# Keeping the weights that one token block uses in f32, in their slots, in a fused retention, scan, memory and expert layer

**Profiler page.** How to read it: one execution, slowest core, us unless ns; L and a number is a source line. 1 busy time by engine, 2 the same in 40 slices (tenths; PEclk the granted TensorE clock), 3 DMA queues, 4 the chain that set the end, 5 groups by cost and what they waited for, 6 DMA issues and landing times.

```text
span 707.4 us, 6697 instructions; the slowest of 8 cores (701.9 to 707.4 us)
## 1 busy us (share of the span) xinstructions
PE 542.9 (77%) x2029; PEld 283.8 (40%) x2050; DVE 475.7 (67%) x1157; ACT 215.9 (31%) x449; POOL 305.3 (43%) x268
## 2 busy tenths in 40 slices
PE   2987979999949988987784955876875775767764
PEld 1445547655526544883232322332332332323321
DVE  5956798888997766636849549459368467386444
ACT  5744317445618353123202112121111112021112
POOL 2871846766755952333362422422432432433300
PEclk9997989999969899998897886876888987898999
DMA  8980600845584599999999999999999999999992
GB/s 251 320 269 22 215 24 15 266 118 165 162 235 120 142 318 304 293 338 341 339 340 341 331 332 343 343 339 341 324 340 345 337 340 326 342 343 340 345 326 88
DMA packets 44946, 190.33 MB, mean 269 GB/s; under 512 B 4720, under 2 KB 4976, under 8 KB 28272
## 3 DMA queue, kind: packets, MB, share of 16 engines
q0 software_dynamic: 18432, 134.23, 55.8%
q1 hardware_dynamic: 25904, 54.95, 25.5%
q10 hardware_dynamic: 576, 0.74, 0.5%
HBM read 189.38 MB, written 0.52 MB: 268 GB/s over the span
## 4 chain that ended last, share of the span: by engine, by line
PE 29%; DMA 27%; DVE 23%; issue 9%; POOL 7%; ACT 4%; POOLq 0%; SPq 0%; DVEq 0%; ACTq 0%
DMA rows<-in_experts,idx 24%; PE main L881 10%; PE main L1065 4%; PE main L850 4%; PE main L849 4%; PE main L848 4%; DVE w L1152 3%; DVE junk L1520 3%; ACT w L702 1%; POOL w L567 1%; DMA stage<-in_weights 1%; DVE match L1506 1%; DVE match L1507 1%; DMA con<-in_con 1%; DVE chosen L1508 1%
## 5 line engine op out<-in xcount | busy, mean ns | idle before, releaser
L881 PE MATMUL main<-rows,diag 128*128 128x512 f32 x512 | 270.6, 692 | 108.8 <-ACT diag L660 108.8
L632 POOL DMA_INDIRECT rows<-in_experts,idx x128 | 137.3, 1073 | 250.3 <-PE main L881 210.1
L1520 DVE CUSTOM_DVE_ANT_0 junk<-rows,x_expert 128x1024 f32<-128x1024 f32 x128 | 153.9, 1224 | 126.8 <-DMA rows<-in_experts,idx 126.5
L881 PEld LDWEIGHTS main<-rows,diag 128*128 128x128 f32 x512 | 111.6, 223 | 267.1 <-issue 134.6
L848 PE MATMUL main<-w,x_split 128*128 128x512 bf16 (+1 forms) x246 | 90.1, 366 | 16.8 <-DVE w L1152 13.3
L850 PE MATMUL main<-w,x_split 128*128 128x512 bf16 (+1 forms) x254 | 93.1, 367 | 0.4
L849 PE MATMUL main<-w,x_split 128*128 128x512 bf16 (+1 forms) x249 | 91.7, 368 | 0.9 <-issue 0.5
L822 ACT ACTIVATE gel<-hid 128x4 f32<-128x4 f32 (+2 forms) x37 | 7.6, 205 | 248.5 <-DVE hid L1520 248.5
L1152 DVE TENSOR_TENSOR w<-stage,w 128x512 bf16<-128x512 f32 x36 | 38.5, 1091 | 14.7 <-ACT w L702 14.0
L567 POOL TENSOR_TENSOR w<-stage,w 128x512 bf16<-128x512 f32 x26 | 36.5, 1417 | 27.3 <-ACT w L702 27.2
L660 ACT ACTIVATE diag<-con,fac 128x128 f32<-128x128 f32 x128 | 41.4, 391 | 8.5 <-DVE fac L1117 8.1
(11 more groups left out here) (330 smaller groups left out, 677.7 us busy)
## 6 DMA issues: line engine op xcount, KB each, us to landing
stage<-in_weights SPq DMA_DIRECT2D x62, 256.0 KB, 5.4
late_stage<-in_weights SPq DMA_DIRECT2D x54, 256.0 KB, 4.4
wq<-in_weights SPq DMA_DIRECT2D x4, 2048.0 KB, 20.7
x_turned<-in_x_turned SPq DMA_DIRECT2D x8, 512.0 KB, 6.5
x_rows<-in_x_rows SPq DMA_DIRECT2D x8, 512.0 KB, 8.1
more_stage<-in_weights SPq DMA_DIRECT2D x12, 256.0 KB, 9.2
rows<-in_experts,idx POOLq DMA_INDIRECT x128, 21.9
mem_t<-in_mem_turned SPq DMA_DIRECT2D x1, 1024.0 KB, 16.6
```

What stands on the lines that cost most here:

```text
L632: pool.indirect_dma_start(buf[n % NBUF][:, :], None, ins["experts"], bass.IndirectOffsetOnAxis(idx[:, n:n + 1], 0)).then_inc(got[n % NBUF] ...
L881: mm = pe.matmul(sum_ps[j][:, :], diag[:, n % 8, :], buf[n % NBUF][:, D + j * HALF:D + (j + 1) * HALF], start=n == 0, stop=n == SLOTS - 1)
L1520: dve.tensor_tensor_reduce(junk[:, n % 2, :], buf[n % NBUF][:, 0:D], xe[:, :], 1.0, 0.0, ALU.mult, ALU.add, hid[:, n:n + 1]).then_inc(dott ...
```

**Starting point.**

| | us |
|---|---|
| median of 3 runs | 718.07 (717.43 to 730.27) |
| span of the profiled execution, slowest core | 707.4 (cores 701.9 to 707.4) |
| TensorE busy | 542.9 (77%) |
| VectorE busy | 475.7 (67%) |
| ScalarE busy | 215.9 (31%) |
| GpSimd busy | 305.3 (43%) |

**Reference program.**

```python
def _rms_norm(x, gain):
...
def reference(x, mem, positions, norm_mix, w_in, ...):
    for l in range(DEPTH):                      # DEPTH = 1
        n = _rms_norm(h, norm_mix[l])
        z = n @ w_in[l]
        q_r, k_r, v_r, g_r, u_s5, q_m, gates = jnp.split(z, offsets, axis=-1)
        ...
        ret = _retention(q_r, k_r, v_r)
        ret = ret * lax.rsqrt(jnp.mean(ret * ret, axis=-1, keepdims=True) + EPS)
        ret = ret.reshape(bsz, seq, RET_V_WIDTH) * jax.nn.silu(g_r.astype(jnp.float32))
        ssm = _s5(u_s5, ...)                    # associative scan over the tokens, gelu, gated linear unit
        mem_n = _rms_norm(mem, norm_mem[l])
        k_m, v_m = jnp.split(mem_n @ w_mem_kv[l], 2, axis=-1)
        mattn = _memory_attention(q_m, k_m, v_m)
        gate_r, gate_s, gate_m = jnp.split(jax.nn.sigmoid(gates.astype(jnp.float32)), N_BRANCHES, axis=-1)
        merged = (gate_r * (ret @ w_branch_ret[l])
                  + gate_s * (ssm @ w_branch_s5[l])
                  + gate_m * (mattn @ w_branch_mem[l]))
        h = h + (merged @ w_out[l]).astype(h.dtype)
        h = h + _peer(_rms_norm(h, norm_ffn[l]), peer_w_q[l], peer_keys[l], peer_u[l], peer_v[l])
    return _rms_norm(h, norm_final)

def _peer(xn, w_q, keys, u_exp, v_exp):         # 8 heads, 16 experts of 16384 each for every token
    q = (xt @ w_q).reshape(t, PEER_HEADS, 2, PEER_HALF)
    s = jnp.einsum("thcd,hcnd->thcn", q, keys).astype(jnp.float32)
    ...                                         # two top 16s, then the top 16 of their sums: idx, w
        ug = jnp.take(u_exp, ib, axis=0)
        vg = jnp.take(v_exp, ib, axis=0)
        hid = jnp.einsum("td,thkd->thk", xb, ug).astype(jnp.float32)
        act = jax.nn.gelu(hid) * wb
        return jnp.einsum("thk,thkd->td", act, vg.astype(jnp.float32))
```

**Modification.** Only `uq`, `k` and `v`, which all eight blocks use, are still split into bf16 pairs. Every other unit is loaded as f32 straight into its slot, in two transfers of 1 MB, and multiplied in f32 (`project_whole`, one matmul for each 128 rows); the operands on the token side (the own block's tokens, memory, branch inputs, merged) are kept in f32 alone. There are six slots where there were five and the late staging buffers. The own block is loaded, squared and split ahead of block 3, into staging buffers that are free once the splits are done. Gates 0, 1 and 2 move ahead of the scan: gate 0 into block 5, gate 1 into block 6, gate 2 behind the own `k`; the own `v` now stands ahead of the first scan product and `q` behind it. The query units of the experts are loaded as their slots come free.

```diff
 UNIT = {u: n for n, u in enumerate(UNITS)}
-SLOT = [0, 1, 2, 3, 4, 3, 0, 1, 4, 2, 3, 0, 1, 4, 2, 3, 0, 1, 4, 2]
-NSLOT = 5
+SPLIT_UNITS = ("uq", "k", "v")
+SLOT_OF = {"uq": 0, "k": 1, "v": 2, "mem": 3, ("gate", 0): 3, ("gate", 1): 5, ("gate", 2): 4, ("gate", 3): 3, "q": 5, "g": 0,
+           ("gate", 4): 1, ("gate", 5): 2, ("br", 0): 4, ("br", 1): 3, ("out", 0): 5, ("out", 1): 0,
+           ("wq", 0): 1, ("wq", 1): 2, ("wq", 2): 4, ("wq", 3): 3}
+FILL_ORDER = [u for u in SLOT_OF if u not in SPLIT_UNITS]
+NSLOT = 6
+BLOCK_ORDER = [0, 1, 2, HB, 3, 4, 5, 6]
+TURN_OF = {b: n for n, b in enumerate(BLOCK_ORDER)}
...
-               4: ([], [("mk",), ("s5", 4)], [("mv",), ("mtab", 0)]),
-               5: ([("lturn", 0), ("lturn", 1), *g[:4]], [("lturn", 2), ("lturn", 3), ("mtab", 1), *g[4:]], [("mtab", 2)]),
-               6: (q[:3], [("gm", 0), ("gm", 1), *q[3:6]], [("gm", 2), ("gm", 3), *q[6:]])}
+    def fill(*unit):
+        return ("fill", unit if len(unit) > 1 else unit[0])
+
+    put(("tokens", 0), ("tokens", 1), ("gain", 0), ("gain", 1), ("x", 0), ("x", 1), *split("uq"), *split("k"), ("rows", 0), ("rope", 0),
+        *split("v"), ("rest",), ("rows", 1))
...
+    put(("u", 0), ("u", 1), ("cs", 0), ("k", 0), ("cs", 1), ("k", 1), ("v", 0), ("tokens", 2), ("x", 2), ("rows", 2), fill("mem"), ("s5", 0),
+        ("v", 1), ("state", 0), ("tokens", OWN), ("x", OWN), ("rows", OWN), ("tokens", 3), ("x", 3), ("rows", 3), ("rope", 1), ("memsq",))
+    between = {2: ([("s5", 1)], [("memsum",)], [("memroot",), ("memgain",)]),
+               3: ([("memdiag",), ("s5", 2)], [("bturn",)], [("memrow",), ("s5", 3)]),
+               4: ([], [("mk",), ("s5", 4)], [("mv",), fill("gate", 0), fill("gate", 1), ("mtab", 0)]),
+               5: ([("lturn", 0), ("lturn", 1)], [("lturn", 2), ("lturn", 3), ("mtab", 1), ("gate", 0), fill("gate", 3)], [("mtab", 2), fill("gate", 2)]),
+               6: ([("gate", 1), fill("q")], [("gm", 0), ("gm", 1)], [("gm", 2), ("gm", 3)])}
     for b in range(2, HB):
         put(("u", b), ("cs", b), *between[b][0], ("k", b), ("state", b - 1), *between[b][1], ("v", b))
-        if b + 2 <= OWN:
+        if b + 2 < OWN:
             put(("tokens", b + 2), ("x", b + 2), ("rows", b + 2))
         put(*between[b][2])
...
-    weave([("gate", 2), ("aturn", 1)], ("br", 0))
-    weave([("gate", 3), ("rturn",), ("amix",)], ("br", 1))
-    o0, o1 = split(("out", 0)), split(("out", 1))
-    put(("gate", 4), *o0[:2], ("y",), *o0[2:3], ("gate", 5), ("mturn",), ("yturn",), *o0[3:5], ("br", 0, 2), ("glu",), *o0[5:],
-        ("br", 0, 1), ("br", 1, 2), *o1[:2], ("br", 0, 0), ("br", 1, 1), ("gturn", 0), *o1[2:5], ("br", 1, 0), *o1[5:], ("load", 0), ("load", 1),
-        ("out_half", 0), ("gturn", 1), ("load", 2), ("out_half", 1),
-        ("out", 0), ("load", 3), ("out", 1), ("hturn", 0), ("hturn", 1), ("hnorm",))
+    put(("u", OWN), fill("g"), ("cs", OWN), ("state", HB - 1), ("gm", 4), ("gm", 5), ("k", OWN), fill("gate", 4),
+        ("gate", 2), fill("br", 0), ("uturn",), ("gm", 6), ("gm", 7), ("v", OWN), fill("gate", 5), ("carry",), ("bu", 0),
+        ("scan", 0), ("q", OWN), fill("out", 0), ("qkturn", 1), ("qkturn", 0), ("unturn", 0, 0), ("gate", 3), fill("br", 1),
+        ("bu", 1), ("late",), ("scan", 1), ("unturn", 0, 1), ("g", OWN), fill("out", 1), ("score",), ("ascore", 0), ("ascore", 1),
+        ("mix",), ("unturn", 1, 0), ("gate", 4), fill("wq", 0), ("aturn", 0), ("unturn", 1, 1), ("skip",), ("retained",), ("aturn", 1),
+        ("gate", 5), fill("wq", 1), ("keys",), ("rturn",), ("amix",), ("y",), ("br", 0, 2), ("mturn",), ("yturn",), ("br", 1, 2), ("glu",),
+        ("br", 0, 1), ("br", 1, 1), ("br", 0, 0), ("gain_rows",), ("br", 1, 0), ("gturn", 0), fill("wq", 2), fill("wq", 3),
+        ("out_half", 0), ("gturn", 1), ("out_half", 1), ("out", 0), ("out", 1), ("hturn", 0), ("hturn", 1), ("hnorm",))
 
     for h in range(PH):
...
-    if 3 * KD <= n < 4 * KD:
-        return n % STAGE
-    first = (n if n < 3 * KD else n - 4 * KD) % (STAGE + MORE_STAGE)
-    return first + MORE_STAGE if n >= 4 * KD and first >= STAGE else first
+    return n % (STAGE + MORE_STAGE)
...
-BUF_SLOT = (5, 3, 0, 1, 4, 2)
+BUF_SLOT = (5, 0, 1, 2, 4, 3)
...
 
-    w = [at("w", 16384 * i, f"w{i}", [P, KD, 2, HALF], BF16) for i in range(NSLOT)]
-    wq = [at("w", 16384 * SLOT[UNIT[("wq", i)]], f"wq{i}", [P, KD, HALF]) for i in range(4)]
+    w = [at("w", 16384 * i, f"w{i}", [P, KD, 2, HALF], BF16) for i in range(len(SPLIT_UNITS))]
+    wf = {u: at("w", 16384 * SLOT_OF[u], "wf_" + "".join(str(x) for x in (u if isinstance(u, tuple) else (u,))), [P, KD, HALF]) for u in FILL_ORDER}
     stage = [at("stage", 2048 * i, f"stage{i}", [P, HALF]) for i in range(STAGE)] \
-        + [at("w", 16384 * SLOT[UNIT["mem"]] + 2048 * i, f"more_stage{i}", [P, HALF]) for i in range(MORE_STAGE)] \
-        + [at("w", 16384 * NSLOT + 2048 * i, f"late_stage{i}", [P, HALF]) for i in range(MORE_STAGE)]
+        + [at("w", 16384 * SLOT_OF["mem"] + 2048 * i, f"more_stage{i}", [P, HALF]) for i in range(MORE_STAGE)]
...
+    def fill_done(eng, unit, half):
+
+        slot = SLOT_OF[unit]
+        eng.wait_ge(filled[slot][half], 16 * (1 + sum(SLOT_OF[u] == slot for u in FILL_ORDER[:FILL_ORDER.index(unit)])))
+
...
-                if b >= 2:
-                    x_low(sp, b - 2)
-                sp.dma_start(xf[b % 2][:, :, :], ins["x_turned"][b]).then_inc(xf_in[b % 2], 16)
+                if b == OWN:
+                    splits_done(sp)
+                    sp.dma_start(xo[:, :, :], ins["x_turned"][b]).then_inc(xo_in, 16)
+                else:
+                    if b >= 2:
+                        x_low(sp, b - 2)
+                    sp.dma_start(xf[b % 2][:, :, :], ins["x_turned"][b]).then_inc(xf_in[b % 2], 16)
             elif k == "rows":
                 b = s[1]
-                if b >= 2:
-                    sp.wait_ge(sq_done, b - 1)
-                sp.dma_start(xn[b % 2][:, :], ins["x_rows"][b]).then_inc(xn_in[b % 2], 16)
+                if b == OWN:
+                    sp.dma_start(xn[1][:, :], ins["x_rows"][b]).then_inc(own_in, 16)
...
                 n = SPLIT_NO[s]
                 if STAGE_BEFORE[n] is not None:
                     low_done(sp, SPLIT_AT[STAGE_BEFORE[n]])
-                elif stage_of(n) >= STAGE + MORE_STAGE:
+                sp.dma_start(stage[stage_of(n)][:, :], ins["split_units"][s[1], s[2]]).then_inc(staged[stage_of(n)], 16)
+            elif k == "fill":
+                unit = s[1]
+                slot = SLOT_OF[unit]
+                before = [u for u in SLOT_OF if SLOT_OF[u] == slot][:[u for u in SLOT_OF if SLOT_OF[u] == slot].index(unit)]
+                if unit == "mem":
+                    splits_done(sp)
+                elif unit == ("gate", 2):
+                    sp.wait_ge(m_ready, 1)
+                    by_pe(sp, ("lturn", 3))
+                elif unit == ("gate", 1):
                     by_pe(sp, ("mv",))
-                sp.dma_start(stage[stage_of(n)][:, :], ins["weights"][s[1], s[2]]).then_inc(staged[stage_of(n)], 16)
-            elif k == "load":
-                unit = UNIT[("wq", s[1])]
-                before = [m for m in range(unit) if SLOT[m] == SLOT[unit]]
-                by_pe(sp, LAST_USE[UNITS[before[-1]]])
-                sp.dma_start(wq[s[1]][:, :, :], ins["weights"][unit].rearrange("k p n -> p k n")).then_inc(wq_in[s[1]], 16)
+                else:
+                    by_pe(sp, LAST_USE[before[-1]])
+                for j in range(2):
+                    sp.dma_start(wf[unit][:, 4 * j:4 * j + 4, :], ins["units"][FILL_ORDER.index(unit)][:, 4 * j:4 * j + 4, :]).then_inc(filled[slot][j], 16)
             elif k == "rest":
                 sp.dma_start(con[:, CON_FIRST:], ins["con"][:, CON_FIRST:]).then_inc(rest_in, 16)
                 sp.dma_start(mem_t[:, :, :], ins["mem_turned"]).then_inc(mem_in, 16)
-            elif s == ("gate", 5):
+            elif k == "keys":
                 sp.wait_ge(x_ready, 2)
...
-                    pool.wait_ge(xf_in[b % 2], 16 * (b // 2 + 1))
-                    pool.tensor_tensor(xf[b % 2][:, :, :], xf[b % 2][:, :, :],
-                                       col("g_mix").unsqueeze(2).to_broadcast([P, KD, P]), ALU.mult).then_inc(xg_pool, 1)
-                    pool.wait_ge(xh_done, b + 1)
-                    pool.tensor_tensor(part[:, :, 1, :], xf[b % 2][:, :, :], part[:, :, 0, :], ALU.subtract).then_inc(xl_pool, 1)
+                    src = x_turned(b)[:, :, :]
+                    if b == OWN:
+                        pool.wait_ge(xo_in, 16)
+                    else:
+                        pool.wait_ge(xf_in[b % 2], 16 * (b // 2 + 1))
+                    pool.tensor_tensor(src, src, col("g_mix").unsqueeze(2).to_broadcast([P, KD, P]), ALU.mult).then_inc(xg_pool, 1)
+                    pool.wait_ge(xh_done, TURN_OF[b] + 1)
...
                 pool.wait_ge(memsq_ready, 1)
```

(118 more changed lines are left out.)

83 lines of the change are left out of this document (27 added, 56 removed).

**After the run.** Slower: a run takes 0.52% more time than it did.

The changed kernel takes 722.45 us (median of 9 runs, 721.44 to 723.64) beside 718.58 for the kernel before (median of 9 on the same chip). The ratio is 1.0052, with a 95% interval of 1.0036 to 1.0067: slower by half a per cent, where 688 us were predicted. The profiled execution took 721.63 us, with a span of 719.6 on core 7. In this and all later runs the device time is about 2 us above the span of the slowest core.

What follows compares the result with a forecast made beforehand. TensorE was taken to bound the kernel wherever operands are ready until the gathers, then expert-row transfers from 321 us. Terms: 7 - 33.3 = -26, plus some 4 us of bandwidth: 718 - 30 = 688 us, range 675 to 703.

Steps and rivals of the forecast that it cites:

- 21 us off TensorE: All 96 whole-width steps (q, g, six gates, branches, output): each saves 0.22 us, 21 us in all.
- the waits for the bf16 splits gone: Chain from first scan product to queries: splits such as 5.86 us of VectorE go, also a 6.48 us weight-tile wait.
- the query projections of the experts 26 us earlier: Start of the expert query projections, 282.3 us before: 7 - 33.3 = -26 us.
- that price: TensorE: an f32 product of 512 columns takes 1.72 / 4 = 0.43 us, against 0.65 for three bf16 passes.
- the memory projections: Memory products before the first scan product: f32 saves some 3.5 us.
- What bounds the stretch: Until the gathers, TensorE bounds wherever its operands are ready; from 321 us, transfers of expert rows (DMA share 0.96).
- Before the first scan product: Up to 174.0 us: three gates +10, v and q change places 0, memory saves 3.5, about +7 us.
- The three gates: Gates moved ahead of the first scan product: 3 x 8 x 0.43 = +10 us there.
- The stretch to the query projections: First scan product to query projections: 108.3 us before, put at 75, with TensorE's work 51 at clock 0.89.
- The bandwidth of the expert rows: Last stage: query weights land before the gathers begin, leaving these some 4 us of bandwidth.
- The way to the other side: Late slot refills, in-order SyncE: TensorE waits some 5 us at most of eight late units, 722 us; no separate chance.

**Why the prediction was wrong.**

The prediction was 688 us, 675 to 703; the changed kernel took 722.45 against 718.58. It priced an f32 product of 128x128 by 512 columns at 0.43 us, below the 0.65 of three bf16 passes, and expected 21 us off TensorE, the waits for the bf16 splits gone, and the query projections of the experts 26 us earlier. The step that failed is that price: it is 0.86 us, and the query projections came 7 us later.

**The main cause: the f32 product costs 0.86 us, not 0.43.** The chain showed a scan product as "1.72 us x4", and 1.72 was divided by four. But the code makes two products there, so each product left two records. The same could have been seen in two groups of the page before, where the code has 256 and 128 products:

```profile
L881 PE MATMUL main<-rows,diag 128*128 128x512 f32 x512 | 270.6, 692 | 108.8 <-ACT diag L660 108.8
...
L1065 PE MATMUL main<-h_t,wq 128*128 128x128 f32 x256 | 30.0, 276 | 0.0
```

In the changed kernel a gate of 8 products takes 6.87 us in 16 records, where 24 bf16 passes of 0.216 took 5.2. So each of the 96 steps costs 0.21 us more than before, not 0.22 less: a term of -21 us is +20, and the memory projections, 32 products of 256 columns, are +3.4 instead of -3.5. With every second f32 step left out, which makes a unit cost what the prediction had assumed (3.44 us), the kernel took 684.6 us, 0.959 of the kernel before; the predicted ratio was 688 / 718 = 0.958. The mis-sized price is thus worth 31.8 us (716.4 - 684.6), of the 34.5 by which the prediction missed. With six of eight steps, the price of three bf16 passes, it took 699.2 us, 0.9795. The f32 price against the bf16 price is thus worth 17 us (716.4 - 699.2). The 716.4 is the changed kernel measured on another chip, whose kernel before was within 1.2 us; on the chip of these two runs the changed kernel with only a buffer of its own for the rows of block 1, which gave nothing, also took 716.4. On why it is so, the Trainium skill's page "FP8 and Floating Point Precision", TensorE Precision Notes, says: "True FP32: 4 passes through PE array". The trace agrees in time: 0.86 us is four times the 0.216 of a bf16 pass. It shows two records a product, not four.

**What bounds the stretch.** The prediction said TensorE wherever its operands are ready. In the changed kernel that is truer than before: busy 122.00 of 122 us up to the first scan product, 86.49 of the next 90, and 3.2 us of waits from 80 to 290 us. This is why most of the price came through: of 24 us by which the f32 products are dearer than three passes, 17 reached the end. In the kernel before TensorE stood idle for 17.7 of 108 us from the first scan product to the queries. The longest of its waits, 7.8 us, was for the retention scores, which VectorE wrote only behind four splits of weights (chain of the kernel before):

```profile
195.96 5.86 DVE w L1152 x4
201.82 0.60 DVE s_t L1360
```

The other waits were for the scan's products and for the gating and merging of the branches; how much of the 17.7 us the splits caused in all was not measured by a run. When a fourth bf16 pass was added to the same units (24 us of work) the time rose by 7 us only, from 711.95 to 719.01. At the same price of 0.86 us a step, the changed kernel (716.4, with the added buffer, on the same chip) and the old one with four passes (719.0) differ by 2.6 us. The change thus swapped waits, which had left room on TensorE, for products that were dearer.

**Before the first scan product.** +7 us was predicted, +26.1 measured (172.7 to 198.8, mean of the cores). The three gates are 20.6 us instead of 10, memory +3.4 instead of -3.5, and one cost was not in the sum at all: the early order. In the changed kernel the rows of block 1 are loaded behind 2 MB of constants and memory rows, and the own block is loaded, scaled and split ahead of block 3; TensorE waits 9.2 us at 33 to 42 us, and the first memory product comes at 69.4 us instead of 59.4. With both put back, the kernel took 707.99 us against 716.36 on the same chip: 8.4 us, the second cost of the change. A buffer of its own for those rows, without the order of the loads, gave nothing (716.40). How the 8.4 divide between the two was not measured by a run of each; the wait at 33 us fell by 6.8 us, and a second one, for the squares of memory, by 3.4.

Gates, memory and early order add up to 34 us (20.6 + 3.4 + 10.0), and 26.1 were measured. The 8 between them are a gain that was not in the sum either. Between 80 and 172 us TensorE of the kernel before stood idle for 5.4 us, at a clock of 0.96; the changed kernel has no wait there, at 0.98 to 1.00. The two together are of the size of that gain, but no run shows them apart. Window and waits of the kernel before (core 6):

```profile
80.00:172.00 92.00, 86.60 (x498) 54.98 (x505) 80.80 (x135) 41.44 (x71) 56.96 (x42) 0.96 0.41 126
PE main L848 <- POOL mem_hl L578: 2.9, 1, 2.9
PE state_ps L935 <- POOL kdec L593: 2.0, 1, 2.0
```

**The stretch to the query projections.** 75 us were predicted, 89.0 measured (198.8 to 287.8), and 74.5 with the f32 steps halved. The length held at the assumed price, but not all of its parts: TensorE was busy for 61.4 us there at a clock of 0.86, where 51 at 0.89 had been estimated, so less of it was exposed chain than thought.

**What of the agreement is luck.** That the kernel with half of the steps lands on the predicted ratio does not make the rest of the sum right. It reached the first scan product 10.1 us later than the kernel before (182.8 against 172.7), where 7 were predicted, but only because the uncounted early order (9.7 us at the first memory product) and the uncounted gain behind it (6.5 us, the gates and memory at the assumed price being 6.9) cancelled for the most part.

**The bandwidth of the expert rows.** 4 us were expected from weights that land earlier. From the first query projection to the end it took 424.1 us before and 427.4 after, then 423.2 after on another chip, and 422.8 to 423.8 in four further kernels with the new loads beside 424.1 for the old kernel with four passes: about 1 us. DMA was busy for 0.99 to 1.00 of the time from 320 to 600 us before and for 0.99 after; there was little to give.

**The way to the other side.** As the strongest way to be wrong the prediction named slots refilled late, with TensorE waiting some 5 us at most of eight units and a time of 722 us. The time came out at 722, but by luck and not by that way: no wait of TensorE for a weight load shows. Gate units landed 5.8 to 14.9 us after their issue, and `q`, issued at 160.9 us, was first multiplied at 203.5:

```profile
L880 PE MATMUL main<-wf_q,x_own_turned x16: 592/592/592, 203.5 to 209.9; 128*128 128x512 f32 x16
L530 SPq DMA_DIRECT2D wf_q<-in_units x2: 328/380/432, 160.9 to 161.3; - x2
```

**The sum**, on the two chips on which the kernel before took the same within 1.2 us: changed 716.4; less 17.2 for the f32 price above the bf16 price, less 8.4 for the early waits, would be about 691, 0.97 of the kernel before. That both together give this was not run; TensorE waits more as it gets lighter, so less may be gained.

**What to carry to other kernels.**

Before a product's type is changed, divide the time of a whole unit by the number of products in the code, not by the records of the trace: here a unit of eight f32 products took 6.87 us and one of 24 bf16 passes 5.2, so splitting in three passes was the cheaper arithmetic. The price of the splits elsewhere was smaller: with TensorE's work held at that of the three passes, the kernel without those splits took 699.2 us beside 711.95, and the dearer products (17 us) and the early waits are what turned this gain into a loss. When the waits of the bounding engine are removed, its own prices decide; ask first what it costs with no wait left. A load that is moved ahead of others takes its place in the queue, so list what it now stands in front of: with 2 MB put ahead of 0.5 MB, and the own block ahead of block 3, TensorE stood still for 9.2 and 7.4 us, and putting both back won 8.4 us.

**What the hardware showed that was not expected.**

- In these traces an f32 matmul leaves two MATMUL records and two LDWEIGHTS records, each MATMUL paced at 0.43 us for 512 columns: 0.86 a product, at the high level of the clock. The loads of f32 weights (190 ns each, beside 96 to 102 for bf16) did not show in that pace.
- In these kernels a denser TensorE had more clock, not less. In the stretch from the first scan product to the query projections the mean granted clock was 0.89 of 2.4 GHz in the kernel before (busy 84%), 0.94 with a fourth bf16 pass (busy 95%), 0.94 in the changed kernel (busy 96%), 0.92 with six of eight f32 steps (92%) and 0.86 with half of them (82%). After standing still it was at the low level, 1.2 GHz: core 7 of the changed kernel, idle from 33 to 42 us, ran at 0.50 in the next 4 us, and again from 71 to 78 behind the second hole:

```profile
33.00:42.00 9.00, 0.00 (x0) 0.00 (x0) 5.09 (x6) 1.90 (x4) 3.42 (x5) 0.67 0.64 211
42.00:46.00 4.00, 3.94 (x10) 1.46 (x11) 3.03 (x4) 0.47 (x1) 2.27 (x4) 0.50 0.61 176
64.00:71.00 7.00, 0.26 (x3) 0.07 (x1) 0.78 (x2) 5.45 (x6) 4.57 (x5) 0.70 0.33 81
71.00:78.00 7.00, 6.38 (x30) 6.38 (x31) 2.68 (x19) 4.01 (x7) 0.00 (x0) 0.50 0.20 71
```

- An earlier issue is not an equally earlier landing. With the DMA engines' busy share at its full (1.02 in the profile's count) from 20 to 30 us and 2 MB issued ahead, a load of 0.5 MB issued 4.8 us sooner landed 1.0 us sooner.
